# Reordering the projection tiles beside the first two attention chunks, with a third accumulator bank and earlier masking

## The edit

In the first attention chunk the projections run v tiles of chunks 1 and 2, in place of u tiles of chunk 0 and v tiles of chunk 1; the u tiles move behind, into the second attention chunk. In that first chunk the heads' sums use banks 2, 3 and 4 in turn, and the projections' ring has 5, 6 and 7; bank 2 goes back to the ring when the last scores of chunk 0 are listed. The mask of a diagonal block is listed one item earlier, and ahead of a head's normalisation. The block selection for chunk 2 is listed earlier, and its maxima are taken in four steps in place of two.

```diff
             elif step[0] == "gs":
                 take(step)
                 put(*step)
-                defer(1, "gmax", step[1], 0)
-                defer(2, "gmax", step[1], 2)
-                defer(3, "gsel", step[1])
+                for r in range(4):
+                    defer(1 + r, "gmax", step[1], r)
+                defer(5, "gsel", step[1])
...
         for r in range(4):
             yield from v_tile(0, r)
-        o.ring[:] = (2, 5, 6, 7)
+        o.ring[:] = (5, 6, 7)
         put("ldx", 2)
         past.add(("R", 0))
-        for g in range(4):
-            yield from u_tile(0, g)
-            yield from v_tile(1, g)
+        for r in range(4):
+            yield from v_tile(1, r)
         put("ldx", 3)
         past.add(("R", 1))
+        for r in range(4):
+            yield from v_tile(2, r)
         yield from rope_pairs(2, (0,))
-        yield from u_tile(1, 0)
+        yield from u_tile(0, 0)
         while ("A", 0) not in past:
             yield None
+        o.ring[:] = (2, 5, 6, 7)
         yield from rope_pairs(2, (1,))
-        yield from u_tile(1, 1)
+        yield from u_tile(0, 1)
+        yield from u_tile(0, 2)
         yield from rope_pairs(2, (2,))
-        yield from u_tile(1, 2)
+        yield from u_tile(0, 3)
+        yield from u_tile(1, 0)
         yield from rope_pairs(2, (3,))
         put("ldrope", 3)
+        yield from u_tile(1, 1)
+        defer(2, "gs", 2)
+        yield from u_tile(1, 2)
+        yield from v_tile(3, 0)
         yield from u_tile(1, 3)
-        defer(2, "gs", 2)
-        yield from v_tile(2, 0)
-        for g in range(3):
-            yield from u_tile(2, g)
-            yield from v_tile(2, g + 1)
+        yield from u_tile(2, 0)
+        yield from v_tile(3, 1)
+        yield from u_tile(2, 1)
+        yield from u_tile(2, 2)
+        yield from rope_pairs(3, (0,))
         yield from u_tile(2, 3)
-        yield from v_tile(3, 0)
-        yield from u_tile(3, 0)
-        yield from rope_pairs(3, (0,))
-        yield from u_tile(3, 1)
-        yield from v_tile(3, 1)
-        yield from rope_pairs(3, (2,))
         rows(2)
         yield 2
+        yield from u_tile(3, 0)
+        yield from rope_pairs(3, (2,))
+        yield from u_tile(3, 1)
         yield from u_tile(3, 2)
...
         def pv(i):
             c, h, b, p = ITEMS[i]
             if b % 2 == 0 and p == b:
-                take(("acc", c, h), 3 + h % 2)
+                take(("acc", c, h), (2, 3, 4)[h % 3] if c == 0 else 3 + h % 2)
...
+            if i >= 2 and ITEMS[i - 2][2] == ITEMS[i - 2][3]:
+                put("tri", i - 2)
             norms()
-            if i >= 3 and ITEMS[i - 3][2] == ITEMS[i - 3][3]:
-                put("tri", i - 3)
```

More of the change, by code:

```diff
@@ L286, in attention @@
         n = len(ITEMS)
-        for i in range(n - 3, n):
+        for i in range(n - 2, n):
             if ITEMS[i][2] == ITEMS[i][3]:
@@ L787, in tensor @@
                 c, h, b, p = ITEMS[i]
-                acc, pt, oc = ps[3 + h % 2], PT[i % 6], (b % 2) * 256
+                acc, pt, oc = ps[bank[("acc", c, h)]], PT[i % 6], (b % 2) * 256
                 ends = block_ends(i)
@@ L1088, in vector @@
             elif kind == "gmax":
-                c, r0 = a
+                c, r = a
                 at.wait_ge(gate_in, c - 1)
-                for r in (r0, r0 + 1):
-                    for h in range(H):
-                        e.max(out=srt[:, r, h * 8:(h + 1) * 8], in_=gm[:, r, h * 8:(h + 1) * 8]).then_inc(gate_max, 1)
+                for h in range(H):
+                    e.max(out=srt[:, r, h * 8:(h + 1) * 8], in_=gm[:, r, h * 8:(h + 1) * 8]).then_inc(gate_max, 1)
             elif kind == "gsel":
@@ L1124, in vector @@
                 n = nACC[("acc", c, h)]
-                acc = ps[3 + h % 2]
+                acc = ps[bank[("acc", c, h)]]
                 lo, oo = (64, 0) if h % 2 == 0 else (0, 64)
```

## The program it belongs to

```python
z = x @ w_in[l]
q = apply_rope(heads(z[..., :o0]), cos, sin)
k = apply_rope(heads(z[..., o0:o1]), cos, sin)
v = heads(z[..., o1:o2])
u_pool = z[..., o2:o3]
gates = jax.nn.sigmoid(z[..., o3:] + b_gate[l])
y_attn = moba_attention(q, k, v).transpose(0, 2, 1, 3).reshape(b, s, D_ATTN) @ w_branch_attn[l]
y_pool = multiscale_pool(u_pool, w_pool[l], pool_scale[l]) @ w_branch_pool[l]
mix = (g_attn * y_attn + g_pool * y_pool) @ w_out[l]
x = layer_norm(DEEPNORM_ALPHA * x + mix, ln1_g[l], ln1_b[l])
ffn = conv_ffn(x, w_ffn_gate[l], w_ffn_up[l], conv_w[l], conv_b[l], w_ffn_down[l])
x = layer_norm(DEEPNORM_ALPHA * x + ffn, ln2_g[l], ln2_b[l])
```

## Where the time went without the edit

| | before |
|---|---|
| median of 3 executions | 961.7 us (960.51 to 1091.92) |
| profiled execution | 960.55 us |
| its span, slowest core | 959.0 us |
| spans of the 8 cores | 956.4 to 959.0 us |
| TensorE (PE) busy | 926.5 us, 97% |
| VectorE (DVE) busy | 584.2 us, 61% |
| ScalarE (ACT) busy | 450.2 us, 47% |
| GpSimd (POOL) busy | 206.1 us, 21% |
| chain that ended last, share of PE | 90% |

### Profiler output for the unedited kernel

One profiled execution on the slowest core, in us unless ns is written; L12 is line 12 of the kernel. 1 busy time (PEld: TensorE's weight loads), 2 busy tenths in 40 slices (PEclk: granted clock), 3 DMA queues, 4 the chain that ended last, 5 costly groups with the idle time before them and its releaser, 6 DMA issues.

```text
span 959.0 us, 16304 instructions; the slowest of 8 cores (956.4 to 959.0 us)
## 1 busy us (share of the span) xinstructions
PE 926.5 (97%) x5014; PEld 474.3 (49%) x5014; DVE 584.2 (61%) x1071; ACT 450.2 (47%) x831; POOL 206.1 (21%) x226
## 2 busy tenths in 40 slices
PE   3998999999999999999999999999999999999996
PEld 1454555666666654444444444444444444444443
DVE  6849756563433343665478878762867666664756
ACT  2265677677777752345434554651004555553000
POOL 5634645311111122545211111010000000000000
PEclk9999999999999999999999999999999999999999
DMA  9973100432412248574456763696425454540221
GB/s 137 186 133 56 57 1 25 84 75 37 78 35 38 46 116 154 143 164 122 129 112 156 154 141 71 154 201 116 143 78 160 85 87 67 87 68 1 99 99 66
DMA packets 31108, 94.91 MB, mean 99 GB/s; under 512 B 4896, under 2 KB 8352, under 8 KB 30256
## 3 DMA queue, kind: packets, MB, share of 16 engines
q0 software_dynamic: 12832, 52.70, 32.8%
q1 hardware_dynamic: 18192, 41.17, 13.3%
HBM read 125.11 MB, written 16.78 MB: 148 GB/s over the span
## 4 chain that ended last, share of the span: by engine, by line
PE 90%; DVE 3%; issue 2%; DMA 2%; POOL 1%; SPq 0%; ACT 0%; DVEq 0%; ACTq 0%; POOLq 0%
PE ps L860 31%; PE ps L880 16%; PE ps L819 11%; PE ps L840 6%; PE ps L711 5%; PE ps L778 3%; PE ps L825 3%; PE ps L830 3%; PE ps L806 2%; PE ps L807 2%; PE ps L783 2%; PE ps L722 2%; PE ps L733 2%; DMA wqk<-wqk 2%; POOL P L1346 1%
## 5 line engine op out<-in xcount | busy, mean ns | idle before, releaser
L860 PE MATMUL ps<-x1T,wgu 128*128 128x512 bf16 x1408 | 310.2, 379 | 0.8 <-DVE hT L1226 0.8
L860 PEld LDWEIGHTS ps<-x1T,wgu 128*128 128x128 bf16 x1408 | 137.5, 98 | 166.7 <-issue 1.9
L957 ACT ACTIVATE PT<-ps 128x512 bf16<-128x512 f32 (+1 forms) x288 | 154.1, 572 | 84.1 <-PE ps L783 59.0
L819 PE MATMUL ps<-xT,wm 128*128 128x512 bf16 x512 | 126.2, 379 | 0.0
L1002 ACT ACTIVATE abuf<-ps 128x512 f32<-128x512 f32 x88 | 52.6, 598 | 138.2 <-PE ps L860 133.0
L1216 DVE SCALAR_TENSOR_TENSOR cbuf<-abuf,small,cbuf 128x512 f32<-128x512 f32 x88 | 66.0, 750 | 83.4 <-ACT cbuf L1005 83.1
L1395 POOL DMA_DIRECT2D wgu<-wgu x44 | 23.7, 539 | 337.6 <-PE ps L860 337.6
L778 PE MATMUL ps<-q,k 72*128 72x256 bf16 x288 | 79.0, 275 | 2.1 <-DMA q<-bT 1.9
L880 PE MATMUL ps<-wda,hT 128*128 128x512 bf16 (+1 forms) x363 | 80.6, 373 | 0.0
L880 PE MATMUL ps<-wdb,hT 128*128 128x512 bf16 (+1 forms) x363 | 80.6, 373 | 0.0
L1366 POOL TENSOR_TENSOR mix<-m,m 128x512 bf16<-128x512 f32 x32 | 41.6, 1301 | 175.7 <-DVE m L1157 175.7
(11 more groups left out here) (150 smaller groups left out, 1209.0 us busy)
## 6 DMA issues: line engine op xcount, KB each, us to landing
wgu<-wgu POOLq DMA_DIRECT2D x44, 512.0 KB, 5.8
wm<-wm POOLq DMA_DIRECT2D x16, 768.0 KB, 8.5
xres<-x SPq DMA_DIRECT2D x16, 512.0 KB, 6.4
x1s<-row SPq DMA_DIRECT2D x16, 512.0 KB, 3.1
row<-x1s SPq DMA_DIRECT2D x16, 512.0 KB, 4.3
out<-row SPq DMA_DIRECT2D x32, 256.0 KB, 2.0
wda<-wd POOLq DMA_DIRECT2D x5, 512.0 KB, 9.3
wdb<-wd POOLq DMA_DIRECT2D x3, 768.0 KB, 19.9
```

The source lines that it names most:

```text
L819: m = e.matmul(out[:, :], wm[w][:, 8 * q + dt, :], xc[c][:, dt, :], start=dt == 0, stop=dt == 7)
L860: m = e.matmul(out[:, :], wgu[n % 3][:, k, dt, :], x1T[half][:, dt, c * 512:(c + 1) * 512], start=dt == 0, stop=dt == 7)
L957: e.activation(out=PT[i % 6][:, 0:n], in_=ps[i % 2][:, 0:n], func=AF.Exp, scale=0.125).then_inc(exp_done, 1)
```

## On the chip

Change in run time: +1.6%.

The changed kernel takes 975.74 us (median of 4 executions, 975.07 to 976.74), against 961.17 us before on the same chip: a ratio of 1.0155, 95% interval 1.0142 to 1.0169. It is slower by 14.6 us, where 955.5 us was forecast. One execution of the kernel before (1091.92 us) and some of the experiments' ran in a slower state, in which the cores of one die show a lower granted clock; the ratios leave these out.

What follows compares the result with a forecast made beforehand. The prediction took TensorE to bound the kernel, so only idle time could be won: 7 us of waits gone less 2 us for the bank gives 5 us, from 960.5 to about 955.5 us, range 951 to 960.5 us.

Steps and rivals of the forecast that it cites:

- the price of the handover: Where chunk 0 ends: chunk 1's head 0 waits in bank 3 for head 7's normalisation, put at 2 us lost.
- TensorE's busy time: Whole kernel: 926.5 of 959.0 us; no matmul is taken away, so only idle time can be won.
- The gain: Between 60 and 200 us: about 7 us of TensorE's waits for the mask and the selection rows go.
- waiting for the mask: Mostly in the first attention chunk: some 5 of 6.3 us go as the mask is listed ahead of the normalisation.
- The wait for the selection rows: Selection rows of chunk 2: the whole 1.9 us goes because the selection is listed earlier.
- the crowded pooling tiles: Second attention chunk: VectorE and GpSimd have room there, so these tiles cost little.
- strongest way to a slower kernel: Second chunk: VectorE and GpSimd fall behind with 15 u tiles, some 6 us new idle time, about 963 us.

## Afterwards

### Why the prediction was wrong

**The main cause.** The kernel took 975.7 us in place of 961.2, mainly because of the order in which accumulator banks are dealt where the first attention chunk ends. The first chunk's eight heads sum in banks 2, 3, 4 in turn, which leaves the two youngest heads in the two banks that are needed next: head 6 in bank 2, which goes back to the projections at that moment, and head 7 in bank 3, where the next chunk's head 0 begins. With the turn 3, 4, 2, and nothing else altered, the changed kernel took 967.4 us in place of 975.7. With the load of xT late as well, the same edit took it from 972.5 to 961.6 us. In the old order of tiles, with the mask early, the turn 2, 3, 4 took 968.8 us and the turn 3, 4, 2 took 959.5. So the handover is worth 8.4 us of the 14.6 by itself, and 9 to 11 us in the two other settings.

**The step that failed: the price of the handover.** The forecast saw that head 0 of chunk 1 would wait for head 7's normalisation, and put it at 2 us, though it counted 2.1 us for the normalisation alone and VectorE's backlog besides. That wait measured 3.1 us. Its twin was not seen: bank 2 came back to the projections' ring with head 6 still in it, and TensorE's matmuls for the rotary tile that drew it waited for 4.1 us. The first wait fed the second. VectorE's next work was the product with that same tile, so it idled for 3.27 us while head 7's normalisation lay behind it in VectorE's list. So 7.1 us of waiting stood where 2 us were counted, and slower matmuls came on top.

**A term that was missing: the clock.** The forecast counted waits alone and took TensorE's busy time, 926.5 us, as fixed. It grew by 7.1 us for the same 5014 matmuls, almost as much as the idle time (8.4 us). With the turn 3, 4, 2 alone busy and idle time fell together, from 933.6 to 929.3 and from 40.9 to 36.1 us; with the load of xT late as well they were 928.0 and 32.3 us. Before the 4.05 us wait four 512-column matmuls took 1.02 us; behind it they took 1.87 and 1.91 us, and the granted clock was 0.73 on average from 85 to 110 us, a mixture of the 2.4 GHz and the 1.2 GHz level. With the turn 3, 4, 2 the longest wait in these 25 us is 1.0 us and the clock is 1.00. The kernel before had the same in small: behind its wait of 1.92 us the clock was 0.71 from 165 to 170 us. The Trainium skill ("TensorE: Matmul & The Clock Gate", section "What's actually happening") says that a gate passes half or all of the clock's pulses by how busy the array has been of late; the trace agrees, with 1.91 us against 1.02 us for four matmuls of the same shape.

**Not foreseen: a load that starts early.** With the pooling tiles out of the first chunk GpSimd has nothing to compute from 50 to 85 us, so it issues the load of xT for chunk 3 at 49.8 us, 0.6 us behind that for chunk 2; before, it came to it at 77.0 us. The slowest of the moves that bring q and k to the attention took 19.0 us to land in place of 14.1, and TensorE waited 3.5 us, again with a lower clock behind (0.66 from 70 to 75 us). With that load issued at 84.1 us the wait was gone and the kernel took 972.5 us; with the turn 3, 4, 2 as well it took 961.6 us, the time before. The Trainium skill ("DMA: Bandwidth & Descriptors", section "Queues, rings and completion order") says that each DMA engine takes turns, packet by packet, between the queues that have work for it. The 19.0 and 14.1 us agree with such sharing; no run here shows the turns themselves.

**The gain was over-sized.** The forecast had 5 of 6.3 us of waiting for the mask go; in the changed kernel 3.4 us went. With the mask's move alone made in the kernel before, it took 959.4 us, 2.2 us faster. Its waits did fall, from 6.3 to 0.3 us, but 4.4 us of waiting for a free accumulator bank came in their place, most likely because VectorE was as good as full there, busy for 18.62 of 20 us from 80 to 100 us. With a third bank besides (turn 3, 4, 2) those went too, and 4.9 us of waits for masks and rotary products stood there, with 959.5 us. VectorE's list was given another order, and the waits moved to what then came later in it.

**Partly right.** The wait for the selection rows, 1.9 us, went away as forecast. That the second chunk had room for the crowded pooling tiles was nearly right: with the turn 3, 4, 2 and the load of xT late, the kernel with the reordering takes 961.6 us and the one without it 959.5 us, so the reordering as a whole costs 2.2 us. The prediction's strongest way to a slower kernel was this crowding, at 6 us more than forecast. It gave about 963 us for it, though 955.5 + 6 is 961.5 us; by either number it was not what made the kernel slow.

### What to carry to other kernels

When banks are dealt in turn, list at each border who holds each bank last and who draws it next; a turn that leaves the youngest holders in the banks drawn first is dear, and a change of the turn's start alone was worth 8.4 and 9.3 us in two orders of tiles here. Price a wait on TensorE with what the clock does behind it: here 8.4 us of new waiting brought 7.1 us of slower matmuls. When work leaves an engine that also issues loads, look at what it now issues earlier and what that shares the DMA engines with.

### What the runs showed of the hardware that was not expected

In the slowest core of each kernel, every wait of TensorE of 3.0 us or more between 60 and 200 us (3.0 to 4.4 us) was followed by a stretch at the lower clock. Waits of about 2 us went either way. Behind 1.92 us in the kernel before the clock was 0.71 from 165 to 170 us, and four matmuls took 1.91 us. Behind 2.17 us with the mask alone moved, and behind 2.00 to 2.19 us in the old order with the turn 2, 3, 4, it stayed at 1.00. Waits of 0.9 to 1.6 us left it at 1.00. So waits of nearly the same length had different prices, and no run here shows what decides between them.

Two mends worth 8.4 and 3.2 us alone were worth 14.1 us together. With the turn 3, 4, 2 alone the cores lay 6.0 us apart in the profiled execution (959.4 to 965.4 us), with the load late as well 2.4 us. The differences go with how long the moves of q and k make TensorE wait: two that did not wait at all for them ended at 959.6 and 960.1 us, and three with a single wait of 3.0 to 3.7 us, and a clock of 0.83 to 0.91 from 60 to 80 us, ended at 963.7 to 965.4 us. Why these moves land late on some cores and not on others was not tried.
